# Two value products of a two-block network: 512 weight columns per matmul instead of 256

## What was changed

Both value products get 2 blocks of 512 columns with 8 units of 2 row tiles, in place of 4 blocks of 256 columns with 4 units of 4 row tiles; bytes per unit stay the same. The evictions write 512 columns each. The last product, `down`, which until now was known by having more than 4 units a block, gets a flag instead (`late`).

```diff
+VB = 512
...
+        narrow_units = [(k, UNIT // VB) for k in range(0, KT, UNIT // VB)]
+
+        def wide(start):
+            return lambda i, k, B: start + (i * B + k) * VB
...
-        G["vb"] = product("vb", w2, 4, CB, full, 2, "b", h_hi, h_lo, plain(O_QB + 2 * DC), ada=(8, 16, 1))
+        G["vb"] = product("vb", w2, 2, VB, narrow_units, 2, "b", h_hi, h_lo, wide(O_QB + 2 * DC), ada=(8, 16, 1))
...
-        G["va"] = product("va", w2, 4, CB, full, 2, "b", h_hi, h_lo, plain(O_VA), ada=(9, 16, 1))
+        G["va"] = product("va", w2, 2, VB, narrow_units, 2, "b", h_hi, h_lo, wide(O_VA), ada=(9, 16, 1))
...
-                            plain(0))
+                            plain(0), late=True)
...
-                elif follower is not None and len(follower.units) <= PARTS:
+                elif follower is not None and not follower.late:
                     prep(follower, 0, 0, (g, i, k), beside, done)
...
-                if last and follower is not None and len(follower.units) > PARTS:
+                if last and follower is not None and follower.late:
                     prep(follower, 0, 0)
...
-            halves(G["vb"], lambda i, k, q: vb_tok[:, q, bass.ds(i * (2 * CB) + k * CB, CB)], ACT.Copy)
+            halves(G["vb"], lambda i, k, q: vb_tok[:, q, k * VB:(k + 1) * VB], ACT.Copy)
...
-            halves(G["va"], lambda i, k, q: va_tok[:, q, bass.ds(i * (2 * CB) + k * CB, CB)], ACT.Copy)
+            halves(G["va"], lambda i, k, q: va_tok[:, q, k * VB:(k + 1) * VB], ACT.Copy)
```

More of the change, by code:

```diff
@@ L74, with __init__ @@
 class Product:
-    def __init__(self, name, weights, blocks, cols, units, body, kind, hi, lo, col, ada=None, early=False):
+    def __init__(self, name, weights, blocks, cols, units, body, kind, hi, lo, col, ada=None, early=False, late=False):
         self.name, self.weights, self.blocks, self.cols = name, weights, blocks, cols
@@ L83, in __init__ @@
         self.col, self.ada = col, ada
-        self.early = early
+        self.early, self.late = early, late
         self.u0 = self.b0 = 0
```

## What the kernel has to compute

```python
def second_block(x, c, ...):
    mod = jax.nn.silu(c) @ w_ada[l] + b_ada[l]
    sh1, sc1, ga1, sh2, sc2, ga2 = jnp.split(mod, N_MOD, axis=-1)
    h = modulate(rms_norm_2(x, g_norm1[l]), sh1, sc1)
    qa, ka, va, oa, gates, qb, kb, vb = jnp.split(h @ w_in[l], IN_SPLITS, axis=-1)
    ...
    h_a = mlstm_bidirectional(q_a, k_a, v_a, g_a)
    ...
    h_b = neighborhood_attention(to_heads(qb), to_heads(kb), to_heads(vb), rpb[l])
    mixed = jnp.concatenate([h_a, h_b], axis=-1) @ w_out[l]
    x = x + ga1[:, None, :] * mixed
    h = modulate(rms_norm_2(x, g_norm2[l]), sh2, sc2)
    x = x + ga2[:, None, :] * conv_glu(h, w_up[l], conv_w[l], conv_b[l], w_down[l])
```

## Baseline

| what | before |
|---|---|
| median of 3 runs | 2410.51 us |
| span of the profiled execution | 2405.4 us |
| TensorE matmul busy | 2242.7 us (93%) |
| VectorE busy | 1791.1 us (74%) |
| ScalarE busy | 924.6 us (38%) |
| matmuls | 16273 |
| `vb` evictions start | 1178.3 to 1213.1 us |
| `va` evictions start | 1340.7 to 1375.5 us |

### Its profile

The page is one execution under the profiler, slowest core; times in us unless marked ns, Lnnn a source line. Parts: engine busy times, 40 slices in busy tenths (PEclk is TensorE's granted clock), DMA queues, the critical chain, the costliest instruction groups (busy, mean ns, idle before and its releaser), DMA issues.

```text
span 2405.4 us, 41562 instructions
## 1 busy us (share of the span) xinstructions
PE 2242.7 (93%) x16273; PEld 2137.8 (89%) x16273; DVE 1791.1 (74%) x2404; ACT 924.6 (38%) x1355; POOL 52.6 (2%) x63
## 2 busy tenths in 40 slices
PE   3299999998989998999999999899999999999998
PEld 2298997788989977899999997689999999999998
DVE  6897998797979987978867867768885656644444
ACT  2154404224634042354443432255543444434343
POOL 0000000000000000023000000000000000000000
PEclk7599999999999999999999999899999999999998
DMA  9988955696988466959948984257875555555553
GB/s 336 361 277 284 304 150 201 226 326 199 309 282 283 137 232 216 333 156 273 370 145 300 360 299 151 95 168 251 275 257 166 183 183 183 183 158 182 180 185 108
DMA packets 413233, 557.39 MB, mean 232 GB/s; under 512 B 25139, under 2 KB 362103, under 8 KB 412868
## 3 DMA queue, kind: packets, MB, share of 16 engines
q1 hardware_dynamic: 409536, 550.70, 69.3%
q0 software_dynamic: 1120, 2.18, 0.5%
q10 hardware_dynamic: 2468, 3.07, 0.4%
HBM read 553.72 MB, written 2.17 MB: 231 GB/s over the span
## 4 chain that ended last, share of the span: by engine, by line
PE 77%; DVE 10%; DMA 7%; issue 4%; ACT 2%; SPq 0%; DVEq 0%; ACTq 0%
PE gemm L1473 70%; DMA w_raw<-in_w_in 4%; DVE ada_acc L994 2%; DMA ada_first<-in_ada_w 2%; PE stat L1493 2%; DVE w_lo L1026 1%; ACT w_hi L708 1%; PE bankO L1544 1%; DVE ss L1221 1%; DMA ada_raw<-in_w_ada 1%; DVE ada_acc L1013 0%; PE bankS L1647 0%; PE bankS L1646 0%; DVE q_tok L1228 0%; DVE k_tok L1228 0%
## 5 line engine op out<-in xcount | busy, mean ns | idle before, releaser
L1026 DVE TENSOR_TENSOR w_lo<-w_raw,w_hi 128x1024 fp32r<-128x1024 f32 (+1 forms) x564 | 675.6, 1210 | 391.2 <-ACT w_hi L708 388.1
L1473 PE MATMUL gemm<-h_hi,w_hi 128*128 128x256 f32 (+2 forms) x3056 | 871.3, 285 | 19.2 <-DVE h_lo L1071 13.9
L1473 PE MATMUL gemm<-h_hi,w_lo 128*128 128x256 f32 (+2 forms) x3056 | 868.5, 284 | 0.0
L1473 PE MATMUL gemm<-h_lo,w_hi 128*128 128x256 f32 (+2 forms) x3056 | 868.4, 284 | 0.0
L708 ACT ACTIVATE w_hi<-w_raw 128x1024 fp32r<-128x1024 f32 (+1 forms) x564 | 571.8, 1028 | 650.1 <-PE gemm L1473 540.1
L1473 PEld LDWEIGHTS gemm<-h_hi,w_hi 128*128 128x128 f32 (+2 forms) x3056 | 587.4, 192 | 21.0 <-issue 16.5
L1473 PEld LDWEIGHTS gemm<-h_lo,w_hi 128*128 128x128 f32 (+2 forms) x3056 | 587.5, 192 | 0.5
L1473 PEld LDWEIGHTS gemm<-h_hi,w_lo 128*128 128x128 f32 (+2 forms) x3056 | 587.2, 192 | 0.3
L994 DVE SCALAR_TENSOR_TENSOR ada_acc<-ada_raw,c_act,ada_acc 128x1024 f32<-128x1024 f32 x288 | 364.2, 1278 | 5.6 <-DMA ada_raw<-in_w_ada 3.0
L1473 PE MATMUL gemm<-G_hi,w_hi 128*128 128x256 f32 x704 | 200.7, 285 | 3.1 <-DVE w_lo L1026 3.1
L1473 PE MATMUL gemm<-G_hi,w_lo 128*128 128x256 f32 x704 | 200.4, 285 | 0.0
(11 more groups left out here) (294 smaller groups left out, 2703.8 us busy)
## 6 DMA issues: line engine op xcount, KB each, us to landing
w_raw<-in_w_in SPq DMA_DIRECT2D x264, 512.0 KB, 5.7
w_raw<-in_w_up SPq DMA_DIRECT2D x176, 512.0 KB, 3.6
ada_raw<-in_ada_w SPq DMA_DIRECT2D x160, 512.0 KB, 6.9
ada_raw<-in_w_ada SPq DMA_DIRECT2D x160, 512.0 KB, 5.1
w_raw<-in_w_out SPq DMA_DIRECT2D x96, 512.0 KB, 6.3
w_raw<-in_w_down SPq DMA_DIRECT2D x64, 512.0 KB, 3.7
ada_first<-in_ada_w SPq DMA_DIRECT2D x32, 512.0 KB, 8.8
ada_late<-in_w_ada SPq DMA_DIRECT2D x32, 512.0 KB, 4.3
```

The source lines that it names most:

```text
L1026: dve.tensor_tensor(w_lo[:, fixed % PARTS, 0:sz], w_raw[:, fixed % RAW, 0:sz], w_hi[:, fixed % PARTS, 0:sz].bitcast(F32), ALU.subtract).th ...
L1473: last = pe.matmul(half(g, k, q), left, right, start=(kt == 0 and j == 0), stop=(u == len(g.units) - 1 and t == nk - 1 and j == len(parts) ...
```

## On the chip

Change in run time: +0.13%.

The kernel after takes 2413.97 us (median of 20 runs) against 2410.71 us before: a ratio of 1.0013 with a 95% interval of 1.0007 to 1.0019, so it is slower by some 3.3 us. Single executions scatter: 2406.16 to 2418.61 us after, 2407.68 to 2412.79 us before. The two profiled executions differ by 6.2 us of span, of which 4.0 us are there already at the first eviction of `kb`, ahead of all that was changed; so the profiles are compared stage by stage.

The account below looks back on a forecast made before the run. TensorE was taken to bound the kernel where the change acts, with the DMA engines full as well. The terms -5.0 + 2.6 + 0.8 + 0.4 + 0.5 = -0.7 us gave 2409.8 us, range 2405.0 to 2414.5 us.

Parts of the forecast that it names:

- The saving of the matmuls: In both value products: 192 fewer matmuls each, about 15 ns apiece, 2.9 us per product; 5 us taken for both.
- The wider last evictions: At the end of a value product: wider last evictions lengthen the 1.74 us wait by 0.4 us.
- The backlog after the first value product: Behind the follower's fourth unit: four more modulation pieces, 5.1 us on VectorE, cost 2.6 us after slack; held-back weight loads 0.8 us.
- The step that failed: After the first value product: TensorE is busy 46.86 of the following 47.90 us, so nothing of the delay is won back.
- The second value product: After it no softmax waits, so only 0.5 us is allowed for the loads.
- strongest way to slower: 512-column matmuls take twice 120 ns, nothing is saved, the backlog stays: 2416 us; slower in any way had chance 0.19.
- The shortage of weights in the second product's follower: Part of the slower case of 2416 us: the product after the second value product runs short of weights.

## Looking back

### Why the prediction was wrong

The forecast was 2409.8 us, a gain of 0.7 us; the kernel takes 2413.97 us, a loss of 3.3 us. That the change would stay within 0.2% came true; its direction did not. The main cause of the loss is the dealing of the pieces of the modulation sum, which VectorE adds up beside the matmuls: it leaves five pieces, with loads for four buffers, behind the fourth unit of the product that follows a value product. With the 512-column matmuls kept and the pieces spread one to a unit, the kernel took 2407.96 us, a ratio to the kernel before of 0.9988 (0.9979 to 0.9997). With 256 columns kept and the pieces dealt as in the change, it took 2420.15 us, 1.0034 (1.0021 to 1.0046). The prediction named this backlog, but put it at too small a price.

- The saving of the matmuls: some 15 ns for each matmul taken away, from the steps of two kinds of matmul in the kernel before, and 5 us taken for both products. Measured: 226.5 ns for 512 columns against twice 120 ns, so 13.5 ns each, and 2.3 us between evictions in each product, 4.6 us. The size was right. The way to it was partly luck: it took a native fp32 matmul for two passes over the columns, which no run tested. The Trainium skill (TensorE: Matmul & The Clock Gate, Back-to-back issue gap) gives N / 2.4 + 2.5 ns for the gap of an isolated matmul, about 216 ns for 512 columns, and about 131 ns for a stream of weight loads and matmuls. Here, with another weight tile ahead of every matmul, the trace shows 226.5 ns; it agrees with neither figure, and the trace decides.
- The wider last evictions, for which the next product waits: 0.4 us forecast; TensorE's wait for them grew from 1.74 to 2.17 us, by 0.43 us. Right.
- The backlog after the first value product: 2.6 us from VectorE's extra pieces and 0.8 us from the weight loads held back behind the loads of the pieces, 3.4 us of stall. Measured: a stall of 4.06 us where there had been 0.29 us, so 3.8 us. VectorE was through with its pieces at 1222.16 us, but its next split began 1.45 us later, when the held-back weights had come; so the loads were the part set too small, and with 256 columns and the same dealing VectorE waited 3.63 us for them. With the load of the fifth piece issued behind the first of these weight loads, TensorE still stalled for 3.12 us, so the two parts cannot simply be taken apart. Slightly too small.
- The step that failed: the stall was counted by its own length alone. The forecast saw that TensorE is busy for 46.86 of the next 47.90 us and would win nothing back, and had no term for a TensorE that runs slower behind the stall. Behind the stall TensorE's granted clock is 0.50, 1.2 GHz instead of 2.4 GHz, and the next scores and sums take 2.07 + 5.08 us instead of 1.13 + 3.57 us: 2.45 us more, a term that the sum lacked. With 32 filler matmuls put into the stall the clock stayed at 1.00 and the two took 1.13 and 3.57 us again, as before the change.
- The second value product: 0.5 us allowed for late loads. Its follower `oa` lost 1.6 us, and TensorE waited 1.62 us for a split whose weights stood in the queue behind the fifth piece. Here the sum was too small by 1.1 us. The size of this wait is that of one execution: in two other kernels with the same code at this place it was 0.90 us (with the filler matmuls) and 2.62 us (with the fifth piece's load moved).

With these sizes the sum is -4.6 + 3.8 + 2.45 + 0.43 + 1.6 = +3.7 us, against 3.3 us by the medians and 3.4 us by the times at which the evictions start; some 0.2 us of the longer wait for the evictions is counted twice in it, as the 2.3 us of a product run to its last eviction. The prediction's strongest way to slower was a 512-column matmul that takes twice 120 ns, so that nothing is saved; that did not happen. The shortage of weights in the second product's follower, which it named beside that, did.

### What to carry to other kernels

Where side work is dealt out by the units of the main work, a change of the number of units per block also changes where that work falls: count the pieces behind each unit on both sides of every seam, and look what stands in the same DMA queue behind a load that waits for a buffer. Price a new stall of TensorE by its length and by the matmuls right behind it at the lower clock; here the second part added 2.45 us to 3.8 us. Before a change is dropped as slower, try its two halves alone: with the wide matmuls and an even dealing the kernel was 3.1 us faster than before.

### What the runs showed of the hardware that was not expected

An idle stretch of 4.06 us was followed by a granted clock of 0.50, and it was back at full level only within the sums that followed. A much shorter wait, 2.17 us for the last evictions of the first value product, ended in two ways: in the profiled executions of the kernel after and of the one with filler matmuls the clock stayed at 1.00, and in those with the pieces dealt evenly and with one load moved it fell to 0.50 a little after the work had begun again, which cost about 1.5 us in the first unit (4.44 and 4.41 against 2.94 us). The same wait took 1.74 us in the kernel before and in the one with 256 columns and the dealing of the change, and left the clock at 1.00 in both. At the start of `oa` waits of 0.90 and 1.62 us left it at 1.00, and waits of 1.84 us (256 columns, the dealing of the change) and 2.62 us (one load moved) were followed by a lower clock. So the length of a wait alone does not tell whether the clock falls: it held through one wait of 2.17 us and fell behind one of 1.84 us. The Trainium skill (TensorE: Matmul & The Clock Gate, What's actually happening) says that the clock is 1.2 or 2.4 GHz by how busy TensorE has been, and that the moment of the change differs from run to run of one kernel; the levels of 0.50 and 1.00 agree, and the two outcomes of the same wait fit this, though they come from one execution each of four kernels. That this is also where the wide scatter of single executions comes from (2406.16 to 2418.61 us) was not tried.
